# Attention in unsplit fp32, with half of the query and output weight chunks unsplit and the probabilities scaled in halves

## What was changed

Queries, keys, values and probabilities (`qt`, `k_t`, `v_z`, `pt`) are kept as plain fp32 and multiplied once each, with no high and low part. The second four of the query chunks and of the output chunks are multiplied as plain fp32 from their raw buffers; `hq` is the state times the gain, made by VectorE, `o_t` the second half of the attention output. ScalarE instead of VectorE takes the queries out of PSUM. The probabilities of a group are scaled and transposed in halves of four heads; those of the first group are scaled before the scores of the second are shifted. Scores are released bank by bank, and the first scores stand one chunk earlier. The second group's exponentials stand behind the copy of the first group's output.

```diff
 WHOLE_I = 2
-WHOLE = frozenset(C_UP1 + 4 * f + WHOLE_I for f in range(PAIRS // 2))
+WHOLE = frozenset([C_UP1 + 4 * f + WHOLE_I for f in range(PAIRS // 2)] +
+                  [c + 4 + i for c in (C_Q, C_WO) for i in range(4)])
+WO_BANKS = (2, 6)
 SPLIT = [c for c in range(CHUNKS) if c not in WHOLE]
...
-            def square_q(j):
+            def queries(j):
                 half = slice(j * 512, (j + 1) * 512)
-                act.wait_ge(q_evicted, j + 1)
-                act.activation(q_sq[0:NQ, half], q_s[0:NQ, half], ACT.Square).then_inc(q_squared, 1)
-
-            def values(x, t, n):
-                return x[0:n, t, :, 0:3:2, :]
-
-            def turned_q_hi(j):
+                act.wait_ge(chunk_used, C_Q + 4 * j + 4)
+                act.activation(q_s[0:NQ, half], ps[0:NQ, j, :], ACT.Copy, scale=r_col[0:NQ, 2, 2:3]).then_inc(q_evicted, 1)
+                act.activation(q_sq[0:NQ, half], ps[0:NQ, j, :], ACT.Square, scale=r_col[0:NQ, 2, 2:3])\
+                    .then_inc(q_squared, 1)
+
+            def turned_q(j):
                 act.wait_ge(q_turned, j + 1)
-                act.activation(qt_h[:, j, :], ps[:, 4 + j, 0:4 * NQ], ACT.Copy).then_inc(qt_hi, 1)
-
-            advance(C_KV + 4)
-            act.wait_ge(kv_zeroed, 4)
+                act.activation(qt[:, j, :], ps[:, 4 + j, 0:4 * NQ], ACT.Copy).then_inc(qt_placed, 1)
+
+            advance(C_Q + 4 - AHEAD)
+            act.wait_ge(kv_zeroed, 2)
             for t, n in ((0, P), (1, LAST_KEYS)):
                 act.wait_ge(kv_evicted, t + 1)
                 act.activation(k_sq[0:n, t, :], kv[0:n, t, 0:KV_HEADS * HD], ACT.Square).then_inc(k_squared, 1)
             for t, n in ((0, P), (1, LAST_KEYS)):
-                act.activation(values(v_zh, t, n),
+                act.activation(v_z[0:n, t, :, 0:3:2, :],
                                kv[0:n, t, KV_HEADS * HD:].rearrange("p (c x d) -> p c x d", c=2, x=2), ACT.Copy)\
-                    .then_inc(v_zhi, 1)
-            advance(C_Q + 4)
-
+                    .then_inc(v_placed_z, 1)
+            queries(0)
             act.wait_ge(k_turned, 4)
             act.wait_ge(gains_ready, 2)
             for x in range(2):
                 part = slice(x * HD, (x + 1) * HD)
-                act.activation(k_h[part, :, x, :], ps[part, 6, 0:2 * WIN].rearrange("p (c n) -> p c n", c=2), ACT.Copy,
-                               scale=qk_gain[part, :]).then_inc(k_hi, 1)
-            turned_q_hi(0)
-            square_q(0)
-            advance(C_Q + 8)
-            square_q(1)
-            turned_q_hi(1)
-            advance(C_WO + 1)
+                act.activation(k_t[part, :, x, :], ps[part, 6, 0:2 * WIN].rearrange("p (c n) -> p c n", c=2), ACT.Copy,
+                               scale=qk_gain[part, :]).then_inc(k_placed, 1)
+            turned_q(0)
+            advance(C_WO + 4 - AHEAD)
+            queries(1)
+            turned_q(1)
...
-            def turned_p_hi(c):
+                    if i == 0:
+                        act.activation(soft[0:NQ, 4, 8 * c:8 * c + 8], soft[0:NQ, 2, 8 * c:8 * c + 8], ACT.Exp)\
+                            .then_inc(sink_exp, 1)
+
+            def turned_p(c):
+                act.wait_ge(p_turned, 2 * c + 2)
                 for x in range(2):
-                    act.wait_ge(p_turned, 2 * c + x + 1)
-                    for t, n in ((0, P), (1, LAST_KEYS)):
-                        act.activation(pt_h[0:n, c, x, t, :], ps[0:n, 4 * c + 2 * x + t, 0:4 * NQ], ACT.Copy)\
-                            .then_inc(pt_hi, 1)
-
-            def weighed_hi(c):
-                act.wait_ge(o_full, c + 1)
-                act.activation(o_h[:, 4 * c:4 * c + 4, :].rearrange("p k n -> p (k n)"), ps[:, 4 * c, 0:4 * NQ],
-                               ACT.Copy).then_inc(o_hi, 1)
+                    act.activation(pt[:, c, x, 0, :], ps[:, S_BANKS[c][2 * x], 0:4 * NQ], ACT.Copy).then_inc(pt_first, 1)
 
             exponents(0, range(8))
-            exponents(1, range(5))
-            turned_p_hi(0)
-            exponents(1, range(5, 8))
-            weighed_hi(0)
-            turned_p_hi(1)
-            weighed_hi(1)
+            turned_p(0)
+            act.wait_ge(o_full, 1)
+            act.activation(o_h[:].rearrange("p k n -> p (k n)"), ps[:, S_BANKS[0][0], 0:4 * NQ], ACT.Copy)\
+                .then_inc(o_hi, 1)
+            exponents(1, range(8))
+            turned_p(1)
             for j in range(2):
-                advance(C_WO + 7 + j)
+                advance(C_UP1 + 1 + j - AHEAD)
...
+            dve.tensor_tensor(hq[:], h[:, :, own], colp[:, PC_MIX + KT:PC_MIX + 2 * KT].unsqueeze(2)
+                              .broadcast_to([P, KT, NQ]), ALU.mult).then_inc(q_gained, 1)
+            advance(C_Q + 2 - AHEAD)
...
-            def scale_p(c):
-                eight = slice(8 * c, 8 * c + 8)
-                dve.wait_ge(p_exp, 8 * (c + 1))
+            def scale_p(c, half):
+                four = slice(8 * c + 4 * half, 8 * c + 4 * half + 4)
+                dve.wait_ge(p_exp, 8 * c + 4 * half + 4)
                 dve.wait_ge(sink_exp, c + 1)
-                dve.tensor_tensor(soft[0:NQ, 0, eight], soft[0:NQ, 3, eight], soft[0:NQ, 4, eight], ALU.add)\
-                    .then_inc(den, 1)
-                dve.wait_ge(den, c + 1)
-                dve.reciprocal(soft[0:NQ, 5, eight], soft[0:NQ, 0, eight]).then_inc(rden, 1)
-                dve.wait_ge(rden, c + 1)
-                dve.tensor_tensor(s[0:NQ, c], s[0:NQ, c],
-                                  soft[0:NQ, 5, eight].unsqueeze(2).broadcast_to([NQ, 8, WIN]), ALU.mult)\
+                dve.tensor_tensor(soft[0:NQ, 0, four], soft[0:NQ, 3, four], soft[0:NQ, 4, four], ALU.add).then_inc(den, 1)
+                dve.wait_ge(den, 2 * c + half + 1)
+                dve.reciprocal(soft[0:NQ, 5, four], soft[0:NQ, 0, four]).then_inc(rden, 1)
+                dve.wait_ge(rden, 2 * c + half + 1)
+                p = s[0:NQ, c, 4 * half:4 * half + 4, :]
+                dve.tensor_tensor(p, p, soft[0:NQ, 5, four].unsqueeze(2).broadcast_to([NQ, 4, WIN]), ALU.mult)\
                     .then_inc(p_ready, 1)
 
-            def turned_p_lo(c):
-                for n, (x, t, size) in enumerate([(x, t, size) for x in range(2) for t, size in tiles]):
-                    dve.wait_ge(pt_hi, 4 * c + n + 1)
-                    dve.tensor_tensor(pt_l[0:size, c, x, t, :], ps[0:size, 4 * c + 2 * x + t, 0:4 * NQ],
-                                      pt_h[0:size, c, x, t, :].bitcast(F32), ALU.subtract).then_inc(pt_lo, 1)
-
-            def split_o(c):
-                dve.wait_ge(o_hi, c + 1)
-                dve.tensor_tensor(o_l[:, 4 * c:4 * c + 4, :].rearrange("p k n -> p (k n)"), ps[:, 4 * c, 0:4 * NQ],
-                                  o_h[:, 4 * c:4 * c + 4, :].rearrange("p k n -> p (k n)").bitcast(F32),
-                                  ALU.subtract).then_inc(o_lo, 1)
+            def turned_p(c):
+                dve.wait_ge(p_turned, 2 * c + 2)
+                for x in range(2):
+                    dve.tensor_copy(pt[0:LAST_KEYS, c, x, 1, :], ps[0:LAST_KEYS, S_BANKS[c][2 * x + 1], 0:4 * NQ])\
+                        .then_inc(pt_last, 1)
...
             dve.wait_ge(bias_landed, 16)
-            shift_scores(0, range(4))
-            evict_q(1)
-            shift_scores(0, range(4, 8))
-            turned_q_lo(1)
+            shift_scores(0, range(8))
+            largest(0)
             means_q(1)
-            largest(0)
+            scale_p(0, 0)
+            scale_p(0, 1)
             shift_scores(1, range(8))
+            turned_p(0)
             largest(1)
-            scale_p(0)
-            advance(C_Q + 5)
-            turned_p_lo(0)
-            advance(C_Q + 6)
-            scale_p(1)
-            split_o(0)
-            advance(C_Q + 7)
-            turned_p_lo(1)
-            advance(C_Q + 8)
-            split_o(1)
-
+            dve.wait_ge(o_hi, 1)
+            dve.tensor_tensor(o_l[:].rearrange("p k n -> p (k n)"), ps[:, S_BANKS[0][0], 0:4 * NQ],
+                              o_h[:].rearrange("p k n -> p (k n)").bitcast(F32), ALU.subtract).then_inc(o_lo, 1)
+            scale_p(1, 0)
+            scale_p(1, 1)
+            turned_p(1)
+            dve.wait_ge(o_full, 2)
+            dve.tensor_copy(o_t[:].rearrange("p k n -> p (k n)"), ps[:, S_BANKS[1][0], 0:4 * NQ]).then_inc(o_placed, 1)
...
-                pe.wait_ge(k_lo, 2)
-                pe.wait_ge(qt_lo, c + 1)
-
-                pe.wait_ge(q_evicted, c + 1)
+                pe.wait_ge(k_placed, 2)
+                pe.wait_ge(qt_placed, c + 1)
+
+                pe.wait_ge(q_squared, c + 1)
                 pe.wait_ge(kv_evicted, 2)
                 pe.wait_ge(mean_ready, 3)
                 pe.wait_ge(beyond_ready, 2)
+                keys = k_t[:, c].rearrange("p x n -> p (x n)")
                 for i in range(4):
```

(143 more changed lines are left out.)

3 lines of the change are left out of this document (removed).

## What the kernel has to compute

```python
def swa_mixer(h, w_qkv, q_gain, k_gain, sinks, w_o, rel_bias):
    q, k, v = jnp.split(h @ w_qkv, ...)        # 16 query heads, 4 key heads, 64 wide
    q = rms_norm(q, q_gain); k = rms_norm(k, k_gain)
    scores = jnp.einsum('bnqhgd,bnkhd->bnhgqk', q, kb) * (HEAD_DIM ** -0.5) + bias
    scores = jnp.where(valid, scores, -jnp.inf)
    m = jnp.maximum(jnp.max(scores, axis=-1, keepdims=True), sink)
    p = jnp.exp(scores - m)
    p = p / (jnp.sum(p, axis=-1, keepdims=True) + jnp.exp(sink - m))
    o = jnp.einsum('bnhgqk,bnkhd->bnqhgd', p, vb)
    return o @ w_o
# layer:  h = h + mixer(rms_norm(h));  h = h + conv_glu_ffn(rms_norm(h))
```

## Baseline

| | before |
|---|---|
| time, median of 3 runs | 508.97 us (508.65 to 510.07) |
| profiled execution, its own time | 508.98 us |
| its span, slowest core | 507.2 us |
| spans of the 8 cores | 504.5 to 507.2 us |
| TensorE (PE) busy | 466.1 us, 92% |
| VectorE (DVE) busy | 410.1 us, 81% |
| ScalarE (ACT) busy | 325.7 us, 64% |
| HBM read | 110.92 MB, 222 GB/s over the span |

### Profiler output for the unedited kernel

The page is one execution under the profiler, slowest core; times in us unless marked ns, Lnnn a source line. Parts: engine busy times, 40 slices in busy tenths (PEclk is TensorE's granted clock), DMA queues, the critical chain, the costliest instruction groups (busy, mean ns, idle before and its releaser), DMA issues. The chain is left out here.

```text
span 507.2 us, 8003 instructions; the slowest of 8 cores (504.5 to 507.2 us)
## 1 busy us (share of the span) xinstructions
PE 466.1 (92%) x2796; PEld 395.0 (78%) x2796; DVE 410.1 (81%) x671; ACT 325.7 (64%) x571; POOL 213.6 (42%) x218
## 2 busy tenths in 40 slices
PE   2899998989799999999999999999739899999995
PEld 2799988988799999999999999975436455455563
DVE  4665658999857799999999977688696887888993
ACT  5466766656535678877778655457644787777871
POOL 6300006888623204546555541141300146777790
PEclk9799999899799999999999999999757999999999
DMA  8976885988469897765666695776114789999980
GB/s 229 297 149 194 222 227 136 199 221 226 112 168 327 295 268 249 233 222 200 224 212 209 206 274 182 245 244 208 51 50 129 236 294 317 337 343 304 340 304 23
DMA packets 37387, 112.90 MB, mean 223 GB/s; under 512 B 3993, under 2 KB 11593, under 8 KB 37347
## 3 DMA queue, kind: packets, MB, share of 16 engines
q1 hardware_dynamic: 30384, 106.53, 65.5%
q10 hardware_dynamic: 6835, 5.80, 7.0%
q0 software_dynamic: 128, 0.05, 0.1%
HBM read 110.92 MB, written 1.45 MB: 222 GB/s over the span
## 5 line engine op out<-in xcount | busy, mean ns | idle before, releaser
L847 DVE TENSOR_TENSOR w_l<-raw_a,w_h 128x1024 fp32r<-128x1024 f32 x129 | 158.1, 1244 | 25.6 <-ACT w_h L582 25.5
L1262 PE MATMUL ps<-hn_s,w_h 128*128 128x392 f32 x480 | 144.3, 370 | 0.3
L582 ACT ACTIVATE w_h<-raw_a 128x1024 fp32r<-128x1024 f32 x129 | 132.9, 1050 | 16.0 <-DMA raw_a<-stream 7.6
L1263 PE MATMUL ps<-hn_s,w_l 128*128 128x196 f32 x480 | 122.1, 254 | 0.0
L1263 PEld LDWEIGHTS ps<-hn_s,w_l 128*128 128x128 f32 x480 | 92.8, 193 | 0.0
L1262 PEld LDWEIGHTS ps<-hn_s,w_h 128*128 128x128 f32 x480 | 91.1, 190 | 1.8 <-issue 1.6
L1262 PE MATMUL ps<-act_s,w_h 128*128 128x392 f32 x304 | 91.2, 371 | 1.0 <-DVE w_l L847 0.6
L847 DVE TENSOR_TENSOR w_l<-raw_b,w_h 128x1024 fp32r<-128x1024 f32 x60 | 73.7, 1252 | 13.6 <-ACT w_h L582 13.6
L1263 PE MATMUL ps<-act_s,w_l 128*128 128x196 f32 x304 | 77.6, 255 | 0.0
L582 ACT ACTIVATE w_h<-raw_b 128x1024 fp32r<-128x1024 f32 x60 | 61.1, 1047 | 4.5 <-PE ps L1333 3.7
L1262 PEld LDWEIGHTS ps<-act_s,w_h 128*128 128x128 f32 x304 | 58.3, 192 | 2.0 <-DVE w_l L847 1.1
(11 more groups left out here) (188 smaller groups left out, 854.0 us busy)
## 6 DMA issues: line engine op xcount, KB each, us to landing
raw_a<-stream SPq DMA_DIRECT2D x136, 512.0 KB, 5.8
raw_b<-stream SPq DMA_DIRECT2D x64, 512.0 KB, 6.3
ring_w<-ws_t ACTq DMA_DIRECT2D x16, 132.0 KB, 4.3
ring_b<-b_s ACTq DMA_DIRECT2D x16, 98.0 KB, 5.5
rel_lines<-line_sb ACTq DMA_DIRECT2D x1, 1138.5 KB, 16.1
h<-x_t SPq DMA_DIRECT2D x8, 130.0 KB, 6.1
bias<-rel_lines ACTq DMA_DIRECT2D x1, 845.2 KB
out<-h SPq DMA_DIRECT2D x2, 138.0 KB
```

What stands on the lines that cost most here:

```text
L582: act.activation(halves(c)[0], raw(c), ACT.Copy).then_inc(hi_split, 1)
L847: dve.tensor_tensor(halves(c)[1], raw(c), halves(c)[0].bitcast(F32), ALU.subtract)\
L1262: pe.matmul(both, stat_h, mov, start=start, stop=False)
L1263: return pe.matmul(both[:, 0], stat_l, mov_h, start=False, stop=stop)
```

## On the chip

Run time went up by 1.1%.

The changed kernel takes 514.65 us (513.71 to 515.83), the kernel before 509.52 us beside it (508.65 to 510.35). The ratio is 1.0106, with a 95% interval of 1.0089 to 1.0124: slower by about 5 us.

The account below looks back on a forecast made before the run. The prediction took attention's softmax chain through VectorE and ScalarE as the bound, with the weight stream setting the pace behind it. 5 us saved, 2.5 given back: 509.0 - 2.5 = 506.5 us, range 502 to 510 us.

Parts of the forecast that it names:

- The first group's probabilities are transposed some 5 us earlier: In attention: transposes, begun at 374.4 us, come some 5 us earlier, no longer waiting for the second group's shifting and maximum.
- The second group's probabilities come about 1 us earlier: In attention: the second group's exponentials start behind the first group's output copy, so its probabilities come only about 1 us earlier.
- the half clock: At the output projection: part of it meets TensorE's half clock, which holds until 385 us; no size was given.
- The projection ends 2 to 3 us earlier: At the end of attention: the output projection was expected to end 2 to 3 us earlier, most of the 5 us given back.
- the 5 us at the front end: In attention: the 5 us expected to be saved by transposing the first group's probabilities earlier.
- A plain chunk costs 0.3 us more than a split one: Query and output chunks: plain 1.94 us, split about 1.6 us with tail; four output chunks plus queries cost about 2.5 us.
- The MLP behind gains as much if the stream does; the plain matmuls there wait 6.4 us for data: Behind attention: weight stream sets the pace, about 2 us ahead of before; 6.4 us without a named engine read as data waits.
- Strongest way to the other side: held raw buffers restart the stream late, 511 us: Weight stream: held raw buffers restart it later than before, making the last MLP late, 511 us; slower had chance 0.16.
- The 2.5 us that were forecast: Whole kernel: net gain of 2.5 us, from 5 us saved in attention and 2.5 us given back.

## Afterwards

### Why the prediction was wrong

The prediction was 506.5 us, a gain of 2.5 us, with a range of 502 to 510 us. Measured were 514.65 us against 509.52, slower by 1.06% (0.89 to 1.24%).

**The main cause of the loss** is the order of instructions on VectorE behind attention. The change drops the `advance` calls that spread the chunk splits among the waits of the output projection, and leaves one call that makes four splits in a row, 4.6 us, between the second addition of the attention output and the copy of the second half of the transposed state. This made two things late. The first split of the up-projection began at 399.26 us, though ScalarE's part of it had long been done, and TensorE waited 1.56 us for it. The second half of the state was ready at about 399.1 us and was copied at 403.81 us instead of 399.85; TensorE waited 2.47 us for what is made of it. Together these are 4.0 us of waiting where the kernel before had 0.94. TensorE started the first plain chunk of the up-projection 3.5 us later than before, and met a lower clock there: granted was 0.67 between 405 and 410 us, and the chunk took 3.11 us instead of 1.94. From the start of attention to that chunk there were 74.9 us instead of 71.8, in the median of the cores, and from there to the end 105.8 instead of 104.6. With that order alone mended, the first two splits back in the waits and the last two behind the second half, both waits are gone, the kernel takes 0.9987 of the time before (0.9971 to 1.0004), and all of the loss is gone. With the first two splits left where they were and only the last two moved behind the half, it takes 1.0031 (1.0007 to 1.0055): the wait for the first split stays at 1.56 us, the other is 0.2. A page of the Trainium skill, "PSUM — Partial Sum Buffer", section "Engine vs sequencer instructions", says that the queues of ScalarE, VectorE and GpSimd are strict FIFO; the trace agrees, as the copy, ready to be made at 399.1 us, ran at 403.81 us behind all four splits.

Point by point:

- *The first group's probabilities are transposed some 5 us earlier.* Right, and more: 367.91 us (first half) and 369.67 us (second half) instead of 374.39. The output projection also began 5.0 us earlier, 377.96 instead of 382.97 us.
- *The second group's probabilities come about 1 us earlier.* Missed. They were transposed at 385.77 us instead of 381.14. They were scaled by 382.45 us (a row of VectorE at 381.48 us, 0.97 long), before by 381.00, so already 1.4 us later; and TensorE's program has all four first output chunks ahead of them, and these ran at the half clock until about 382.7 us. Before, that transposition stood ahead of the projection.
- *The projection ends 2 to 3 us earlier.* This is the step that failed first. Its last addition came at 397.86 us instead of 397.30. The second group's values are weighed at 387.84 us, before at 387.03; behind that stand four plain chunks from 390.48 us on, where before six split ones began at 388.55. Two chunks fewer save 2.8 us (1.40 each); the start is 1.9 us later; and each plain chunk takes 1.77 us (390.48 to 392.25), 0.37 more than a split one, 1.5 us for four. Together 0.6 us lost. So the 5 us at the front end were spent inside attention, before anything behind it. From the start of the projection to its last addition there were 19.9 us instead of 14.3. Of the difference, 3.2 us are the second group's transposition and weighing, which now stand inside the projection (4.7 us from 385.77 to 390.48, before 1.5), 1.5 us are the plain chunks, and 0.9 us are the half clock, which cost 2.2 us over the first four chunks (7.81 us instead of four times 1.40) and before 1.3 us over the first two. The half clock was named in the prediction without a price. On the two cores that had the full clock by then, the last addition came 2.2 us earlier after the start of attention than in the kernel before (64.4 against 66.5 us), as forecast; on the other six at 66.3 to 66.8 us.
- *A plain chunk costs 0.3 us more than a split one.* Right: 0.37 us. The Trainium skill, "FP8 and Floating Point Precision", section "TensorE Precision Notes", gives true FP32 as four passes through the array; the pace agrees: by that page, as an estimate, four passes of the 0.23 us at which the products of a split chunk follow each other would be 0.92 us, and half of a plain chunk, one product, took 0.89.
- *The MLP behind gains as much if the stream does; the plain matmuls there wait 6.4 us for data.* Misread. That idle time was 6.4 us before and 6.7 us after, in 22 pieces of 0.3 us in both, and it stayed at 6.7 us with the order mended and two raw buffers more. It is time between two weight loads while the matmuls run on, two pieces in each plain chunk. Between 410 and 475 us the matmuls were busy 64.07 of 65 us in the kernel before and waited 0.5 us for other engines, 0.2 us in the changed one. A DMA share of 0.99 there did not mean that TensorE waited for it.
- *The missing step* is VectorE. The prediction looked at TensorE and the stream behind attention, put nothing into its sum for VectorE, and so took it that the MLP begins as soon as the projection has ended. The change rewrites VectorE's program in just that place. In the kernel before VectorE was busy 4.89 us of the 5 us from 390 us on, mostly with splits; in the changed one 1.11 us, with the same kind of work put off. Four splits in one piece, at the moment when TensorE needs the first of them and a short copy, are on the path. This is the step that made the kernel slower; the missed gain of the projection alone leaves it at the time before, as the run with the mended order shows.
- *Strongest way to the other side: held raw buffers restart the stream late, 511 us.* The sign came true, not the mechanism. The hold is real: the stream moved nothing between 375 and 390 us and waited up to 27.5 us for plain chunks. But two raw buffers more, with the order as it was, left the time 4.3 us above the kernel before (mean of four cores), and the stretch from attention to the plain chunk at 75.0 us; and the order alone, with the buffers still held, took the loss away. With the order mended, the same two buffers went with another 2.3 us less, which the scatter and the clock make uncertain.

With the order mended, TensorE needs 70.8 to 70.9 us from the start of attention to the plain chunk instead of 71.8, 0.9 us less, of which the whole time shows 0.13% (between a gain of 0.29% and a loss of 0.04%). Even this does not come from inside attention, where the last addition comes 66.7 to 67.0 us after the start (cores 4 to 7), against 66.2 to 66.5 before: it is the wait of 0.94 us for the second half, which the kernel before has and the mended order has not. The 2.5 us that were forecast were not there.

Left open is how much the plain query chunks alone cost, and whether fewer plain output chunks would keep the 5 us of the front end; neither was tried.

### What to carry to other kernels

When a change takes work off an engine, read where the rest of its program now stands: four pieces of 1.2 us that used to fill waits cost 5 us once they stood together behind those waits, as TensorE needed the first of them at once and a short copy behind the last. Look at each wait of the engine that is served, as two of them can come from one call. Follow each rewritten engine up to the first instruction that another engine waits for, and count what is ahead of it in that program, not how busy the engine is. And an idle time that no engine ends is no wait for data unless something stands still: divide it by its count, and look at what ran meanwhile.

### What the runs showed of the hardware

The clock made the late start dearer. On all eight cores of the changed kernel the first plain chunk, behind TensorE's idle piece of about 2.5 us, took 3.06 to 3.63 us; on all eight cores of the kernel before it took 1.93 or 1.94 us. The granted clock on the slowest core fell to 0.67 in those 5 us, between its levels of 2.4 and 1.2 GHz. With two splits ahead the chunk took 1.94 us at most.

Where the clock fell made a difference. In the profiled execution with two raw buffers more and four splits ahead, it fell on cores 4 and 7 at the plain chunk, behind the idle 2.5 us: the chunk took 3.08 and 3.10 us, and 106.8 us followed from its start to the end. On cores 5 and 6 the products behind the idle 1.56 us already ran slowly (granted was 0.70 between 400 and 405 us on core 5). They only filled the second wait, which was 1.2 us instead of 2.5: the chunk took 1.93 us, came no later (75.1 us after the start of attention against 75.0), and 105.2 and 105.4 us followed. So the fall at the plain chunk went with about 1.5 us more to the end, and the one that lay ahead of a wait cost nothing that shows, two cores each in one execution.

Against the mended order, two splits ahead cost 1.8 us of delay and 0.44% of the time, 2.2 us; four cost 4.0 us of delay and 1.19%, 6.1 us. The intervals leave 1.2 to 1.5 us of doubt in each.
